# A two-model transformer kernel: the first stage's shift and scale loaded and summed in four column parts, and half of x copied by ScalarE

## What was changed

The shift and scale weights come in four parts of 256 columns (each as four transfers: two halves of the rows, for scale and shift), part 0 ahead of weight blocks 0 and 1 and the rest behind. Both end as columns directly: the shift by products of 128 x 128 pieces with a column of silu(c), the scale by VectorE's sum over seven of its eight row tiles, and products with ones and of the last row tile. Each part gives two tiles of h, and the pair's products of these tiles are put between the parts' sums. ScalarE copies x tiles 4 to 7 in place of VectorE, and the bias products move to banks 2 and 3, behind these copies.

```diff
+        def first_sum_pe(pe, c):
+            def shift(t, k):
+                return nc.tensor.matmul(shift_bank(c)[:, t:t + 1], first_part(c, 0, k)[:, t * P:(t + 1) * P],
+                                        cact[:, k:k + 1], start=(k == 0), stop=(k == KD - 1))
+            pe.wait_ge(first_landed[first_index(c, 0, 0)], 16)
+            if c >= 2:
+                pe.wait_ge(shift_ready, c - 1)
+            for k in range(4):
+                shift(0, k)
+            pe.wait_ge(first_landed[first_index(c, 1, 1)], 16)
+            pe.wait_ge(ada_used, 2 * c + 2)
+            for t in range(2):
+                col = B[7][:, 2 * c + t:2 * c + t + 1]
+                nc.tensor.matmul(col, ada_sum[:, FPART * c + t * P:FPART * c + (t + 1) * P], ones[:, 0:1],
+                                 start=True, stop=False)
+                last = nc.tensor.matmul(col, first_part(c, 1, KD - 1)[:, t * P:(t + 1) * P], cact[:, KD - 1:KD],
+                                        start=False, stop=True)
+            last.then_inc(first_scale, 1)
+            pe.wait_ge(first_landed[first_index(c, 0, 1)], 16)
+            for k in range(4, KD):
+                shift(0, k)
+            for k in range(KD):
+                last = shift(1, k)
+            last.then_inc(first_shift, 1)
+        def first_sum_dve(dve, line, c):
+            acc = ada_sum[:, FPART * c:FPART * (c + 1)]
+            for k in range(KD - 1):
+                if k % 4 == 0:
+                    dve.wait_ge(first_landed[first_index(c, 1, k // 4)], 16)
+                if k == 0:
+                    line(nc.vector.tensor_scalar(acc, first_part(c, 1, k), cact[:, 0:1], None, ALU.mult))
+                    continue
+                line.settle()
+                line(nc.vector.scalar_tensor_tensor(out=acc, in0=first_part(c, 1, k), scalar=cact[:, k:k + 1], in1=acc,
+                                                    op0=ALU.mult, op1=ALU.add), ada_used if k in (3, KD - 2) else None)
+        def first_norm_dve(dve, line, c):
+            v = nc.vector
+            a, b = 2 * c, 2 * c + 2
+            dve.wait_ge(first_scale, c + 1)
+            line(v.tensor_tensor(mod[:, 8 + a:8 + b], B[7][:, a:b], cols[:, 1, 8 + a:8 + b], ALU.add))
+            line.settle()
+            line(v.scalar_tensor_tensor(out=scale_col[:, a:b], in0=mod[:, 8 + a:8 + b], scalar=1.0, in1=cols[:, 0, a:b],
+                                        op0=ALU.add, op1=ALU.mult))
+            line.settle()
+            if c == 0:
+                dve.wait_ge(rstd_ready, 1)
+            if a >= XT:
+                dve.wait_ge(x_second, b - XT)
...
+            scaled(a)
+            dve.wait_ge(first_shift, c + 1)
+            line(v.tensor_tensor(mod[:, a:b], shift_bank(c)[:, 0:2], cols[:, 1, a:b], ALU.add), shift_ready)
+            scaled(a + 1)
+            dve.wait_ge(shift_ready, c + 1)
+            lower(a)
+            lower(a + 1)
@@ scalar
+            for j in (4, 5):
+                take_x(j)
+            norm_root_act(act, line, 0)
+            split_hi(act, line, 0)
+            split_hi(act, line, 1)
+            for j in (6, 7):
+                take_x(j)
             act.wait_ge(cols_ready, 2)
...
             bias_act(act, line)
-            norm_root_act(act, line, 0)
-            split_hi(act, line, 0)
-            split_hi(act, line, 1)
-            ada_row_act(act, line)
             norm_act(act, line, 0, ACT.Silu)
@@ vector
+            dve.wait_ge(cact_ready, 1)
+            first_sum_dve(dve, line, 0)
             dve.wait_ge(tables_in, 16 * 4)
...
+            split_lo(dve, line, 0)
+            split_lo(dve, line, 1)
+            for c_ in range(FPARTS):
+                if c_:
+                    first_sum_dve(dve, line, c_)
+                first_norm_dve(dve, line, c_)
+            first_half_lo(dve, line, 0)
@@ tensor
-            pe.wait_ge(x_ready, KD)
-            for kk in range(KD):
-                ada_first_pe(pe, kk)
-                if kk == 0:
-                    bias_pe(pe)
-                elif kk == 2:
-                    first_norm_pe(pe)
-            ada_row_pe(pe)
-            ada_pe(pe, 1)
+            pe.wait_ge(x_ready, XT)
+            first_sum_pe(pe, 0)
+            first_norm_pe(pe)
+            bias_pe(pe)
+            first_sum_pe(pe, 1)
+            pe.wait_ge(lo_ready, 2)
+            product_pair_tiles(pe, 0, B, (0, 1))
+            first_sum_pe(pe, 2)
+            product_pair_tiles(pe, 0, B, (2, 3))
+            first_sum_pe(pe, 3)
+            product_pair_tiles(pe, 0, B, (4, 5, 6, 7))
             ffn_pe(pe, "F0", 0, 2, 7)
```

More of the change, by code:

```diff
@@ L278, in program @@
         setup_sw = sem("setup_sw")
-        row_ps = sem("row_ps")
-        row_sb = sem("row_sb")
+        first_scale = sem("first_scale")
+        first_shift = sem("first_shift")
+        shift_ready = sem("shift_ready")
+        x_second = sem("x_second")
         bias_out2 = sem("bias_out2")
@@ L497, in final_dve, with first_index, first_part @@
                                                  ALU.mult), fin_odd)
-        def first_tile(q, kk):
-            return ada_first[:, 8 * q + kk, :]
+        FPARTS = 4
+        FPART = D // FPARTS
+        def first_index(c, q, half):
+            return 4 * c + 2 * (1 - q) + half
+        def first_part(c, q, k):
+            a = FPART * (k % 4)
+            return ada_first[:, first_index(c, q, k // 4), a:a + FPART]
         def load_ada(pool, q, kk, l, col, i=None):
@@ L641, in residual_dve @@
                 return
-            dve.wait_ge(sq_ready, line.value(x_ready))
+            dve.wait_ge(sq_ready, line.value(x_ready) + KD - XT)
             line(nc.vector.tensor_tensor(sumsq[:, :], sumsq[:, :], sq[:, :], ALU.add), sum_ready)
@@ L673, in product_pair, with product_pair_tiles @@
         def product_pair(pe, m, banks):
+            pe.wait_ge(lo_ready, FIRST[NEXT[m]] + 2)
+            product_pair_tiles(pe, m, banks, range(KD))
+        def product_pair_tiles(pe, m, banks, tiles):
             n = FIRST[NEXT[m]]
-            pe.wait_ge(lo_ready, n + 2)
-            for k, (xh, xl) in enumerate(H_TILES):
+            for k in tiles:
+                xh, xl = H_TILES[k]
                 pe.wait_ge(hhi_ready, KD * m + k + 1)
@@ L757, in norm_act @@
                 act.wait_ge(t_ready, KD * m + j + 1)
+                if m == 0:
+                    act.wait_ge(shift_ready, j // 2 + 1)
                 shift = mod[:, 24 * m + j:24 * m + j + 1] if m < 6 else small[:, 7:8]
@@ L799, in program, with x_before @@
         NORM_OF = {"F0": 0, "QKV": 1, "F1": 2, "F2": 3, "HIN": 4, "F3": 5, "P2": 6}
-        RES_OF = {"F0": 1, "WO": 2, "F1": 3, "F2": 4, "HO": 5, "F3": 6, "OUT": 7}
+        RES_OF = {"F0": 0, "WO": 1, "F1": 2, "F2": 3, "HO": 4, "F3": 5, "OUT": 6}
+        XT = KD // 2
+        def x_before(name):
+            return XT + KD * RES_OF[name]
         def ffn_pe(pe, name, fidx, q0, parts):
@@ L810, in up @@
                     if m == s == 0:
-                        product_pair(pe, NORM_OF[name], B)
+                        if name != "F0":
+                            product_pair(pe, NORM_OF[name], B)
                         continue
@@ L820, in ffn_pe @@
             pe.wait_ge(g_ready, 1 + KF * (fidx + 1))
-            xb = KD * RES_OF[name]
+            xb = x_before(name)
             with pe.Fori(0, KD // 2) as i:
@@ L837, in ffn_pe @@
                         last.then_inc(used, 1)
[L839 to L845, removed]
         quads = rows[:, 0, :]
@@ L870, in ada_quads_dve @@
         def ada_quads_dve(dve, line, q0, parts):
-            dve.wait_ge(ada_done, 3 if q0 == 2 else 4)
+            dve.wait_ge(ada_done, 1 if q0 == 2 else 2)
             a, b = 8 * q0, 8 * (q0 + parts)
@@ L887, in bias_pe @@
             pe.wait_ge(tables_in, 16 * 4)
-            nc.tensor.matmul(B[4][0:NBIAS, :], table[:, 640:640 + NBIAS], table[:, 0:T], start=True, stop=True)
-            nc.tensor.matmul(B[7][0:NBIAS, 0:P], table[:, 640:640 + NBIAS], table[:, T:640],
+            pe.wait_ge(x_second, KD - XT)
+            nc.tensor.matmul(B[2][0:NBIAS, :], table[:, 640:640 + NBIAS], table[:, 0:T], start=True, stop=True)
+            nc.tensor.matmul(B[3][0:NBIAS, 0:P], table[:, 640:640 + NBIAS], table[:, T:640],
                              start=True, stop=True).then_inc(bias_ps, 1)
@@ L894, in bias_act @@
             act.wait_ge(bias_ps, 1)
-            line(nc.scalar.activation(bias_rows[:, 0:T], B[4][0:NBIAS, :], ACT.Copy), bias_sb)
-            line(nc.scalar.activation(bias_rows[:, T:640], B[7][0:NBIAS, 0:P], ACT.Copy), bias_sb)
+            line(nc.scalar.activation(bias_rows[:, 0:T], B[2][0:NBIAS, :], ACT.Copy), bias_sb)
+            line(nc.scalar.activation(bias_rows[:, T:640], B[3][0:NBIAS, 0:P], ACT.Copy), bias_sb)
             act.wait_ge(bias_sb, 2)
             act.dma_start(bias_line.ap(), bias_rows[:, :]).then_inc(bias_lines_out, 16)
[L900 to L923, removed]
@@ L925, in ada_dve, with shift_bank @@
```

(57 more changed lines are left out.)

## The program it belongs to

```python
mod = (silu(c) @ ada_w[layer] + ada_b[layer]).reshape(B, 3, 3, 1024)     # shift, scale, gate of 3 sublayers
shift, scale, gate = mod[:, :, 0], mod[:, :, 1], mod[:, :, 2]
h = rms_norm(x, norm_g[layer, 0]) * (1.0 + scale[0]) + shift[0]
x = x + 0.5 * gate[0] * swiglu(h, ffn_w_in[layer, 0], ffn_w_down[layer, 0])
# ... attention or a recurrent mixer, a second feed-forward; two layers, then a second model's block
```

## Where the time went without the edit

| what | us |
|---|---|
| median of 3 runs | 2434.63 (2431.94 to 2436.33) |
| span of the profiled execution | 2435.2 |
| PE (matmul) busy | 2385.0 (98%) |
| DVE (VectorE) busy | 1273.8 (52%) |
| ACT (ScalarE) busy | 861.1 (35%) |

### Its profile

How to read it: one execution, slowest core, us unless ns; L and a number is a source line. 1 busy time by engine, 2 the same in 40 slices (tenths; PEclk the granted TensorE clock), 3 DMA queues, 4 the chain that set the end, 5 groups by cost and what they waited for, 6 DMA issues and landing times.

```text
span 2435.2 us, 30379 instructions
## 1 busy us (share of the span) xinstructions
PE 2385.0 (98%) x11030; PEld 1908.2 (78%) x11030; DVE 1273.8 (52%) x1951; ACT 861.1 (35%) x1320; POOL 203.1 (8%) x337
## 2 busy tenths in 40 slices
PE   7999999999899999999999999999999999999998
PEld 4888888677588888888888878888888888867666
DVE  5886334455568883343333345554533333459554
ACT  3222223566443222232232243434432222344353
POOL 1212000000001110000000013331000000021100
PEclk9999999999999999999999999999999999999999
DMA  7899432321149983323333321222233333242221
GB/s 267 272 288 290 118 95 66 102 61 52 48 126 290 294 251 109 94 76 93 102 95 107 92 78 54 60 56 75 78 104 95 100 112 95 65 96 55 64 58 52
DMA packets 420386, 285.27 MB, mean 117 GB/s; under 512 B 22691, under 2 KB 397789, under 8 KB 420305
## 3 DMA queue, kind: packets, MB, share of 16 engines
q1 hardware_dynamic: 397888, 207.64, 29.4%
q0 software_dynamic: 20896, 73.80, 9.2%
q10 hardware_dynamic: 1520, 2.77, 0.3%
HBM read 281.85 MB, written 6.72 MB: 118 GB/s over the span
## 4 chain that ended last, share of the span: by engine, by line
PE 91%; DVE 3%; ACT 2%; DMA 1%; issue 1%; SPq 1%; POOL 0%; ACTq 0%; DVEq 0%; POOLq 0%
PE bank L666 13%; PE bank L667 13%; PE bank L668 13%; PE bank L834 7%; PE bank L836 7%; PE bank L835 7%; PE bank L1442 4%; PE bank L1444 4%; PE bank L1443 4%; PE bank L1469 2%; PE bank L701 2%; PE bank L703 2%; PE bank L702 1%; PE bank L1087 1%; PE bank L1114 1%; PE bank L681 1%
## 5 line engine op out<-in xcount | busy, mean ns | idle before, releaser
L624 DVE TENSOR_TENSOR w_lo<-raw,w_hi 128x1024 fp32r<-128x1024 f32 (+1 forms) x333 | 435.7, 1309 | 430.3 <-ACT w_hi L606 425.7
L606 ACT ACTIVATE w_hi<-raw 128x1024 fp32r<-128x1024 f32 (+1 forms) x333 | 371.8, 1117 | 479.9 <-PE bank L668 243.0
L666 PE MATMUL bank<-h_hi,w_hi 128*128 128x512 f32 x1344 | 523.1, 389 | 1.8 <-DVE w_lo L624 1.8
L667 PE MATMUL bank<-h_lo,w_hi 128*128 128x512 f32 x1344 | 522.9, 389 | 0.0
L668 PE MATMUL bank<-h_hi,w_lo 128*128 128x512 f32 x1344 | 522.8, 389 | 0.0
L666 PEld LDWEIGHTS bank<-h_hi,w_hi 128*128 128x128 f32 x1344 | 252.3, 188 | 55.3 <-DVE w_lo L624 2.7
L668 PEld LDWEIGHTS bank<-h_hi,w_lo 128*128 128x128 f32 x1344 | 252.3, 188 | 52.4
L667 PEld LDWEIGHTS bank<-h_lo,w_hi 128*128 128x128 f32 x1344 | 252.3, 188 | 52.0
L834 PE MATMUL bank<-g_hi,w_hi 128*128 128x512 f32 x704 | 277.8, 395 | 0.0
L836 PE MATMUL bank<-g_hi,w_lo 128*128 128x512 f32 x704 | 276.0, 392 | 0.0
L835 PE MATMUL bank<-g_lo,w_hi 128*128 128x512 f32 x704 | 273.2, 388 | 0.0
(11 more groups left out here) (407 smaller groups left out, 3056.5 us busy)
## 6 DMA issues: line engine op xcount, KB each, us to landing
raw<-in_ffn_w_in SPq DMA_DIRECT2D x176, 512.0 KB, 3.9
ada<-in_ada_w POOLq DMA_DIRECT2D x128, 512.0 KB, 5.0
raw<-in_ffn_w_down SPq DMA_DIRECT2D x64, 704.0 KB, 4.6
raw<-in_hgrn_w_in SPq DMA_DIRECT2D x32, 512.0 KB, 4.1
raw<-in_attn_w_qkv SPq DMA_DIRECT2D x24, 512.0 KB, 3.8
raw<-in_w_in SPq DMA_DIRECT2D x22, 512.0 KB, 3.8
ada_first<-in_ada_w SPq DMA_DIRECT2D x16, 512.0 KB, 10.8
bias_scratch<-bias_lines POOLq DMA_DIRECT2D x14, 320.0 KB, 9.1
```

The lines of the kernel that those rows point to most:

```text
L606: line(nc.scalar.activation(w_hi[:, n % 2, 0:k * P], raw[:, n % 4, 0:k * P], ACT.Copy), hi_ready)
L624: line(nc.vector.tensor_tensor(w_lo[:, n % 2, 0:k * P], raw[:, n % 4, 0:k * P], w_hi[:, n % 2, 0:k * P].bitcast(F32), ALU.subtract), lo_ready)
L666: nc.tensor.matmul(out_ap, wh, xh, start=(k == 0), stop=False)
L667: nc.tensor.matmul(out_ap, wh, xl, start=False, stop=False)
```

## A guess before measuring

The tensor engine was taken as the bound: second sum near 33 us, three parts of 10 to 11 us and last tiles' products end the pair near 66 to 67 us, about 9 later; forecast 2443.5 us, range 2437.5 to 2450.

## On the chip

Change in run time: +0.91%.

The changed kernel takes 2457.22 us (2455.32 to 2458.73) against 2434.62 us before: slower by 22.6 us, ratio 1.0091 with a 95% interval of 1.0079 to 1.0103.

The account below looks back on a forecast made before the run.

Parts of the forecast that it names:

- "Slower": Whole kernel: an added serial loop between tensor engine and VectorE, little of it absorbed later; chance of slower 0.77.
- The pair's end at 66 to 67 us: First pair of weight blocks: its products end near 66 to 67 us, about 9 later than the 57.77 us before.
- The main sum: Up to the pair's end: second sum's start near 33 us, three parts of 10 to 11 us, last tiles' products.
- The second sum's start near 33 us: Part 1: VectorE's sum starts near 33 us, since part 0's h waits for ScalarE's root, splits, copies and bias rows.
- A cycle of about 11 us a part: Loop per part: sum 2.9, scale products 1.4, shift products 4.3, then normalization steps 2.3 us, all in order.
- The price of 0.36 us a product: Column products of shift and scale: 0.36 us each, from eight that took 2.87 us before the change.
- The forecast's 28.8 us for all 80 products: Column products of all four parts: 20 a part at 7.2 us, 28.8 us of tensor engine time.
- The end, one cycle and a last tile's products: Last stretch to the pair's end: the last of three parts of 10 to 11 us, then the last tiles' products.
- The way to the other side: Loop: products 0.24 us at full clock, a part 8 us, pair's end near 59 us or earlier, 2436 us; faster 0.07.

## Looking back

### Why the prediction was right in direction and wrong in size

The forecast was 2443.5 us (2437.5 to 2450); measured were 2457.22 us against 2434.62 us before.

Main cause of the loss: the four parts put the tensor engine's work for shift and scale, and most of the first pair's products, into a stretch that it runs mostly at half clock, and it has to wait there for VectorE's sums. The first pair of weight blocks ends at 57.77 us before and 78.61 us after. Up to there the tensor engine is busy 55.35 us instead of 41.90 (13.4 us more) and idle 14.3 us instead of 6.9 (7.4 us more). The work itself didn't grow: at the 0.10 us that one instruction took at full clock, the 160 column instructions of the four parts would be 16 us (an estimate), where the row, turning and column products that they replace took 19.5 us.

Three kernels show it. Making each sum one part ahead, so that the tensor engine no longer waited for the sums of parts 1 to 3, took 2446.04 us: the idle time fell to 7.5 us, the busy time was still 52.7 us, and the pair ended at 69.24 us. Putting the shift back to row products inside the parts took 2448.99 us, with the pair's end at 73.03 us. Both together took 2439.83 us: in its profiled execution the clock was 1.00 from 34 us on, the busy time was 42.8 us, and the pair ended at 59.94 us. By the medians the handover is worth 11.2 us and the clock 6.2 us in this order, and with the row products first 8.2 us and then 9.2 us, since waits and column products both came with a low clock, and it stayed up only without both. Even then five of ten executions took 2442 us or more at a lower granted clock, and the median stays 5 us above the kernel before; why is open.

- "Slower", by a serial loop of VectorE's sum, scale products, shift products and normalization, little of it absorbed later: right, though in the loop itself the tensor engine hardly waits (1.0 and 0.2 us for the sums of parts 2 and 3), because it multiplies the tiles of earlier parts meanwhile. The loop is on the chain, no transfer is in it, and the tensor engine's wait for weights behind the setup stayed at 1.7 us. 20.8 of the 22.6 us are lost by the end of the pair.
- The pair's end at 66 to 67 us: wrong, it was 78.61 us. The sum failed in three of its terms, which add up to the 12 us that were missing. The main sum had no clock in it: small products were priced at one rate, and the loop was taken to run at it.
- The second sum's start near 33 us: it was 36.57 us, 3.6 us later. Half of that is the clock: the norm product took 2.06 us instead of 1.16, and the bias products 2.3 us (1.86 and 0.44 on the chain) instead of 1.41 (1.03 and 0.38). The rest is in the steps of ScalarE and VectorE behind them, which the prediction named but did not add up one by one.
- A cycle of about 11 us a part: two cycles measured 13.5 and 12.4 us, 3.9 us more in all. In the first, the sum took 3.6 us instead of 2.9 (seven dependent operations, 0.52 us apart, not the 0.41 estimated), the scale products 1.8 instead of 1.4, the twelve shift products 5.1 instead of 4.3, and the normalization 2.95 instead of 2.3. The price of 0.36 us a product came from a row of eight products (38.42 us on) in which the clock fell: the granted clock, third number from the end, was 1.00 until 39 us, 0.61 from 39 to 40 and 0.50 behind it, in the kernel before:

```profile
38.00:39.00 1.00, 1.00 (x11) 0.98 (x10) 0.00 (x0) 0.00 (x0) 1.00 (x3) 1.00 1.19 290
39.00:40.00 1.00, 1.00 (x8) 1.00 (x7) 0.00 (x0) 0.00 (x0) 0.30 (x1) 0.61 1.21 290
40.00:41.00 1.00, 1.00 (x7) 1.00 (x6) 0.00 (x0) 0.00 (x0) 0.00 (x0) 0.50 1.20 300
```

A product is really 0.20 us at full clock or 0.43 us at half, and the loop's shift products ran at half. The forecast's 28.8 us for all 80 products came close by luck (30.9 us by their rows): some ran at full clock, and the rest made up for it.
- The end, one cycle and a last tile's products: from the last sum's start at 62.48 us to the pair's end it took 16.1 us where about 11.5 had been counted. The tensor engine runs the products of tiles 4 to 7 all behind the last shift, 7.4 us from 71.20 us on, at half clock until 75 us; the prediction had the earlier tiles' products hidden.
- The way to the other side, products at full clock for 0.24 us each (0.20 measured), shorter steps of VectorE and a part in 8 us: its condition did not come, and VectorE's steps were longer, but the direction for the clock is shown. With the sums ahead and row products the clock is 1.00 from 34 us on, and a cycle then takes 8.6 us (a part's turning starts at 36.34, 44.97 and 53.63 us).

On the sum of 256 columns the Trainium skill has a rule (VectorE: DVE Perf Modes, section "The TRN2 errata — SBUF-src ops pay a fixed extra latency per instruction"): a cost per instruction that many small tiles pay many times. The trace agrees: four operations of 256 columns come to 2.1 us at 0.52 us from start to start (0.49 us by their own rows), one of 1024 took 1.28 us.

### What to carry to other kernels

Cutting this load into parts paid in no kernel here: the best took 2439.83 us against 2434.62. What it lost depended on how the parts overlap and on the clock: ask which engine begins part c + 1 while part c is still with the other, and put the next part's sum ahead of this part's consumer. Price small products at both clock levels, and take the level from the granted clock of the very stretch that the row comes from; products that move one column each are cheap at full clock (0.20 us here), but in four kernels here, the one before among them, the clock fell to half while they ran. Where a stage only waits for transfers, count the engine time the new form adds: here 20 column products a part replaced row products that had run while the transfers were landing.

### What the runs showed of the hardware

TensorE's clock fell to 1.2 GHz while the engine was busy without a break: with each sum one part ahead it was 1.00 from 46 to 48 us, behind 512-column products, and 0.50 from 48 to 52 us in products of one column, 2.00 us busy of every 2.00. Before the change it had stayed at 1.00 from 20 to 39 us, through row products of 512 columns with gaps between them, and fell in the column products that began at 36.55 us. The Trainium skill tells of the clock falling in waits (TensorE: Matmul & The Clock Gate, section "HAM oscillation — how this bites in real kernels"). With each sum ahead and row products the trace agrees: busy 0.00 us from 24 to 26 us, at 0.94, and 0.50 from 26 to 28 us; the fall at 48 us with the sums ahead came without a wait.

Nor do the instructions alone fix the clock: two kernels whose tensor engine runs the same instructions up to the norm product, at 22 to 23 us, had 0.50 (row products alone) and 1.00 (each sum ahead as well) from 20 to 21 us.

The load of a 128 x 128 fp32 operand with one moving column took 0.10 us an instruction from start to start at full clock and 0.21 us at half, so load and product together follow the clock; no run separates the two. The Trainium skill (TensorE: Matmul & The Clock Gate, section "LDWEIGHTS (loading the stationary operand)") gives P / 1.2 ns for a load of P columns and names no clock in it; for 128 columns an estimate from it is 107 ns. The runs agree at full clock and show twice that at half.
